# Prompt attention: turning the probabilities by a product with a diagonal matrix of reciprocal sums

**Profiler page.** The page is one execution under the profiler, slowest core; times in us unless marked ns, Lnnn a source line. Parts: engine busy times, 40 slices in busy tenths (PEclk is TensorE's granted clock), DMA queues, the critical chain, the costliest instruction groups (busy, mean ns, idle before and its releaser), DMA issues.

```text
span 1145.0 us, 13960 instructions
## 1 busy us (share of the span) xinstructions
PE 965.4 (84%) x5183; PEld 570.9 (50%) x5183; DVE 408.9 (36%) x888; ACT 232.8 (20%) x502; POOL 98.3 (9%) x162
## 2 busy tenths in 40 slices
PE   7999989999899999998999930887777687656995
PEld 6777757777676655556864520222222233222441
DVE  0212586565332465653114461111111111115464
ACT  0122111222240355553000010110100100011323
POOL 0121211212111000000000004000000000002000
PEclk9999989999999999999999955898989999877998
DMA  9668768979675211110486052699999999914000
GB/s 380 237 239 313 274 243 292 330 266 347 220 280 198 98 47 29 60 56 25 147 363 280 37 204 92 257 424 427 425 429 425 424 428 426 424 54 145 21 37 20
DMA packets 62366, 269.73 MB, mean 236 GB/s; under 512 B 8313, under 2 KB 8606, under 8 KB 51814
## 3 DMA queue, kind: packets, MB, share of 16 engines
q1 hardware_dynamic: 42694, 200.20, 44.5%
q0 software_dynamic: 11840, 40.46, 9.6%
q10 hardware_dynamic: 7776, 28.32, 6.5%
HBM read 249.87 MB, written 19.08 MB: 235 GB/s over the span
## 4 chain that ended last, share of the span: by engine, by line
PE 69%; DMA 16%; DVE 7%; ACT 2%; issue 2%; SPq 1%; POOL 1%; ACTq 0%; DVEq 0%; POOLq 0%
PE ps L662 16%; DMA arena<-in_wexp 13%; PE ps L1031 9%; PE ps L1086 5%; PE ps L950 5%; PE ps L988 5%; PE ps L788 4%; PE ps L824 3%; PE ps L750 3%; PE ps L655 3%; PE ps L721 2%; PE ps L1048 2%; DMA arena<-in_state 2%; PE ps L857 2%; PE ps L848 1%
## 5 line engine op out<-in xcount | busy, mean ns | idle before, releaser
L662 PE MATMUL ps<-arena 128*128 128x260 f32 x960 | 224.3, 390 | 6.2 <-DMA arena<-in_w 6.2
L662 PEld LDWEIGHTS ps<-arena 128*128 128x128 f32 x960 | 181.4, 193 | 41.4 <-issue 8.5
L1031 PE MATMUL ps<-arena 128*64 128x512 f32 x576 | 144.1, 658 | 45.7 <-DMA arena<-in_wexp 33.9
L1031 PEld LDWEIGHTS ps<-arena 128*64 128x64 f32 x576 | 48.0, 151 | 130.4 <-issue 112.5
L1370 DVE SCALAR_TENSOR_TENSOR arena<-arena,vec 128x512 f32<-128x512 f32 x120 | 81.9, 745 | 0.0
L1840 POOL DMA_DIRECT2D arena<-in_kv x96 | 51.9, 541 | 284.8 <-issue 278.8
L1048 PE MATMUL ps<-arena 128*64 128x512 f32 x288 | 65.8, 598 | 9.3 <-DVE arena L1774 9.3
L1772 DVE TENSOR_TENSOR arena<-ps,arena 128x256 f32<-128x256 f32 x18 | 7.6, 425 | 184.3 <-ACT arena L1266 184.3
L1086 PE MATMUL ps<-arena 128*128 128x512 f32 x128 | 57.6, 609 | 4.7 <-ACT arena L1305 4.7
L988 PE MATMUL ps<-arena 128*128 128x512 f32 x128 | 55.5, 593 | 1.8 <-DVE arena L1624 1.8
L950 PE MATMUL ps<-arena 128*128 128x260 f32 x256 | 56.3, 383 | 0.7 <-issue 0.7
(11 more groups left out here) (266 smaller groups left out, 1070.6 us busy)
## 6 DMA issues: line engine op xcount, KB each, us to landing
arena<-in_wexp SPq DMA_DIRECT2D x36, 2048.0 KB, 21.5
arena<-in_kv SPq DMA_DIRECT2D x160, 272.0 KB, 8.8
arena<-in_wexp SPq DMA_DIRECT2D x36, 1024.0 KB, 24.1
arena<-in_kv POOLq DMA_DIRECT2D x96, 272.0 KB, 7.1
arena<-in_w ACTq DMA_DIRECT2D x36, 512.0 KB, 7.2
y_scratch<-arena ACTq DMA_DIRECT2D x18, 512.0 KB, 9.6
arena<-in_wpair SPq DMA_DIRECT2D x8, 640.0 KB, 3.9
y_scratch<-arena SPq DMA_DIRECT2D x1, 4096.0 KB, 13.8
```

The source lines that it names most:

```text
L662: y = mm(ps[:, b + h, 0:TH], w[:, k], xT[:, k, h * TH:(h + 1) * TH], start=(k == 0), stop=(k == KD - 1))
L1031: y = mm(ps[64 * x:64 * x + 64, 2, :], xgT[:, k, 64 * x:64 * x + 64], w[:, x, k * 512:(k + 1) * 512], start=(k == 0), stop=(k == KD - 1))
```

**Starting point.**

| what | value |
|---|---|
| median of three runs | 1147.64 us (1145.86 to 1148.41) |
| the profiled execution | 1146.75 us, span 1145.0 us |
| TensorE products busy | 965.4 us, 84% of the span |
| VectorE busy | 408.9 us, 36% |
| ScalarE busy | 232.8 us, 20% |
| granted clock, 384 to 526 us where looked at | 1.00 |
| granted clock, 526 to 528, 528 to 530, 530 to 532 us | 0.85, 0.50, 0.80 |
| granted clock, 532 to 540 us | 1.00 |

**Computes.**

```python
def mla_prompt_attend(q_lat, q_rope, c_kv, k_rope):
    ...
    for i in range(s_len // Q_BLOCK):
        q0, q1 = i * Q_BLOCK, (i + 1) * Q_BLOCK
        s = latent_scores(q_lat[:, q0:q1], q_rope[:, q0:q1], c_kv[:, :q1], k_rope[:, :q1])
        mask = pos[None, :q1] <= pos[q0:q1, None]
        p = jax.nn.softmax(jnp.where(mask, s, NEG_INF), axis=-1).astype(c_kv.dtype)
        outs.append(jnp.einsum('bhqk,bkl->bqhl', p, c_kv[:, :q1]))
```

**Modification.** VectorE no longer scales the tile of probabilities. It multiplies the identity matrix by the column of reciprocal sums, which gives a diagonal matrix of 128 x 128 per query tile, in a buffer of its own. In place of the turn against the identity, TensorE makes an ordinary product of the unscaled block with that diagonal matrix.

```diff
+A_DG = A_PRB + 2 * 1280
+assert A_DG + 8 * P <= A_WUQ and A_PAIR + 2 * PAIRW <= A_HT
...
+        dg = at(A_DG, 8 * P).rearrange("p (x i q) -> p x i q", x=2, i=4)
...
-                            y = tr(ps[:, bank, c0 + j * P:c0 + (j + 1) * P],
-                                   prob[:, x, POFF[i] + j * P:POFF[i] + (j + 1) * P], ident)
+                            y = mm(ps[:, bank, c0 + j * P:c0 + (j + 1) * P],
+                                   prob[:, x, POFF[i] + j * P:POFF[i] + (j + 1) * P], dg[:, x, i], start=True, stop=True)
...
-                    q = prob[:, x, POFF[i]:POFF[i] + (i + 1) * P]
-                    v.tensor_scalar(q, q, rr[:, x, i:i + 1], None, ALU.mult).then_inc(s_pr, 1)
+                    v.tensor_scalar(dg[:, x, i], ident, rr[:, x, i:i + 1], None, ALU.mult).then_inc(s_pr, 1)
```

More of the change, by code:

```diff
@@ L163 @@
 A_PRB = A_V + 2 * NPR
-assert A_PRB + 2 * 1280 <= A_WUQ and A_PAIR + 2 * PAIRW <= A_HT
+A_DG = A_PRB + 2 * 1280
+assert A_DG + 8 * P <= A_WUQ and A_PAIR + 2 * PAIRW <= A_HT
 A_PT = A_WUQ
```

**Outcome.** The kernel now needs 1.2% more time.

The changed kernel took 1160.89 us (median of 4, 1160.18 to 1162.11) against 1147.18 us (median of 4, 1145.86 to 1148.41) for the kernel before, timed with it: a ratio of 1.0121, 95% interval 1.0103 to 1.0138. It is slower by some 13.7 us, and 11.4 us above the upper end of the range that was forecast. The profiled span is 1158.4 us, 13.4 longer.

A forecast was written before the change was run, and what follows sets the result against it. TensorE was taken to set the pace in the prompt attention; 0.4 us of added products minus 0.2 to 0.3 us gained at the last head meant no measurable change: 1147.5 us, range 1145.0 to 1149.5.

The forecast's parts named there:

- the price of a product: Prompt attention, TensorE: 160 full products in place of turns cost 2.5 ns more each, about 0.4 us on the path.
- What bounds the stage: Prompt attention: TensorE sets the pace; the 18.7 us chain per pair of heads is TensorE except 0.70 us of VectorE.
- The saving on VectorE: VectorE's scaling in prompt attention: some 0.4 us saved per head, 6 us in all, nearly all off the path.
- The last heads: Last head of prompt attention: its largest tile ready about 0.2 us earlier, its second part perhaps 0.1 us.
- The strongest rival, a clock kept up by full products: Last values step: full products keep the clock up, 1.6 us come back, time 1145.0 us; chance of faster 0.15.

**Why the prediction was wrong.**

The prediction was no change, 1147.5 us with a range up to 1149.5; the change cost 13.7 us.

**The step that failed: the price of a product.** It was put as "the value projection's sixteen products of the same shape ... took 1.78 us, 111 ns each", so 160 products would cost only 2.5 ns more than turns, 0.4 us in all. The sixteen were records, and the code behind that line makes eight products (four key tiles times two halves of the latent): a float32 product of 128 columns is two records of 111 ns, 223 ns in all, where a turn is one of 109. The term should have been 160 x 114 ns, 18.2 us. The changed kernel's trace has 320 records on the product's line, where the turn had 160; with the product put in alone, against the identity and with VectorE's scaling kept, the kernel took 1160.28 us, as slow as the whole change. **That second record of each float32 product, on an engine that sets the pace, is the main cause: ten blocks of a head took 2.23 us in place of 1.09.** The trace of before held it already: sixteen records for eight products in the code.

**What bounds the stage: right up to the last three heads.** The forecast had TensorE setting the pace, and in the middle of the stage the chain of waits is TensorE but for 0.7 us per pair. The added time is on the path in full there: 1.14 us per head for thirteen heads, 14.8 us. Issuing every turn twice instead, which adds no product and changes no other engine's work, took 1160.42 us.

**The saving on VectorE buys nothing in the middle of the stage: right.** VectorE's scaling shrank from 24.8 us (four shapes, 7.8 + 6.7 + 5.7 + 4.6) to 18.3 us, 6.5 us and not 6; with and without that saving the ratios of the kernel with the product to the kernel before are 1.0121 (1.0103 to 1.0138) and 1.0110 (1.0093 to 1.0127), with intervals that overlap.

**The last heads: right that they are an exception, with the larger effect overlooked.** The forecast took the gain there to be a diagonal that is ready 0.2 to 0.3 us earlier. It is worth less: with the product alone and VectorE's scaling kept, TensorE waited 0.50 us for the last head, with the diagonal 0.37, and from the first scores of the last pair to the next stage it took 19.10 us against 19.03. What the forecast did not have is that the blocks of the last three heads, 30 x 0.114 = 3.4 us more work, filled gaps of TensorE and that a dip of the clock did not come. TensorE's timeline of the kernel before, 513 to 533 us (start us, us, what, idle before in brackets; line 848, after the change 850, makes the blocks, 857 or 859 the values, 950 or 952 is the next stage):

```profile
517.77 2.37 PE L857 MATMUL ps<-arena 128*64 128x512 f32 x16 [1.11 <-DVE arena L1549]
...
525.13 0.66 PE L848 MATMUL ps<-con,arena 128*128 128x128 f32 x4 [1.54 <-DVE arena L1540]
526.08 0.85 PE L848 MATMUL ps<-con,arena 128*128 128x128 f32 x6 [0.29 <-ACT arena L1205]
527.61 3.94 PE L857 MATMUL ps<-arena 128*64 128x512 f32 x16 [0.69 <-ACT arena L1205]
532.30 0.90 PE L950 MATMUL ps<-arena 128*128 128x260 f32 x3 [0.75 <-issue]
```

And of the kernel after, 527 to 547 us:

```profile
533.08 2.37 PE L859 MATMUL ps<-arena 128*64 128x512 f32 x16 [0.69 <-ACT arena L1207]
...
540.41 2.55 PE L850 MATMUL ps<-arena 128*128 128x128 f32 x20 [0.37 <-DVE arena L1541]
543.65 2.37 PE L859 MATMUL ps<-arena 128*64 128x512 f32 x16 [0.69 <-ACT arena L1207]
546.77 0.46 PE L952 MATMUL ps<-arena 128*128 128x260 f32 x1 [0.74 <-issue]
```

The waits in brackets ahead of the turns and values sum to 3.63 us before and 1.75 after: 1.88 us of gaps were filled. The last values step fell from 3.94 to 2.37 us, 1.57 us back. Together that is the 3.4 us. In the kernel before, products in the last three heads alone left the length of this end at 19.1 us.

**The strongest rival, a clock kept up by full products: half right.** The last values step did shorten from 3.94 to 2.37 us, at a granted clock of 1.00, but the same happened when turns were issued twice, and the 1.6 us are small beside 18.2.

The sum by the traces: the next stage begins 14.5 us later (532.30 against 546.77), that is 14.8 for the thirteen heads, less 0.24 by which the profiled execution was ahead when the first pair began, less 0.13 at the end of the stage. At 1046 us, behind the expert stage with its waits for weights, 13.6 of the 14.5 are left. In the traces of the three experiments that kept float32 (products alone, every turn twice, products in three heads) the same stretch was shorter too, by 0.9 to 1.4 us, however much or little they added; so the 0.9 is not put down to the product, and its cause stays open.

**What to carry to other kernels.**

Before a price per instruction is read from a row, hold its count against the products that the code makes: a float32 product shows as two records, a turn as one, and so their records look alike (275 and 273 ns, 111 and 109 ns of pace) while the products cost twice as much. In float32, folding a scaling into a turn is free only if TensorE has time to spare; where it sets the pace, VectorE's work that it takes over was free already. With the probabilities and the diagonal in bfloat16 the same fold took 1141.27 us, 0.6% less than the kernel before. At the end of a stage, where another engine's chain sets the pace, the same added work can cost nothing.

**What the runs showed of the hardware.**

A record's price depended on the type and kind: at a granted clock of 1.00, 128 columns took 56 ns as a bfloat16 product, 109 ns as a float32 turn and 223 ns in two records as a float32 product. I had not expected the bfloat16 product to cost half a turn.

At the end of the stage the clock stayed up in the runs that gave TensorE more to do there, whether it turned or multiplied. The views are 3 us windows over TensorE's last values step (start:end, length, busy with count, granted clock, DMA share, GB/s); first the kernel before:

```profile
528.00:531.00 3.00, 3.00 (x12) 0.53 0.00 0
```

the kernel after:

```profile
542.60:545.60 3.00, 2.31 (x16) 1.00 0.01 3
```

every turn issued twice:

```profile
535.40:538.40 3.00, 3.00 (x23) 1.00 0.01 3
538.40:541.40 3.00, 2.47 (x23) 1.00 0.02 5
541.40:544.40 3.00, 2.31 (x17) 1.00 0.01 3
```

and the bfloat16 product, which has the least work there:

```profile
515.00:518.00 3.00, 1.29 (x12) 1.00 0.01 3
518.00:521.00 3.00, 1.28 (x12) 0.79 0.01 3
521.00:524.00 3.00, 3.00 (x10) 0.50 0.02 5
524.00:527.00 3.00, 2.26 (x11) 0.50 0.17 49
```

The granted clock fell from 1.00 (2.4 GHz) to 0.50 (1.2 GHz) behind the stretches in which TensorE stood still longest: in the bfloat16 kernel it was busy 2.57 of 6 us from 515 to 521 us. That kernel's last values step took 4.53 us against 2.31 in the middle of its stage, and the 256 records of the next stage that follow took 58.37 us against 56.36 in the kernel before: faster blocks cost it some of their gain at the end. With turns issued twice the clock stayed at 1.00 from 384 to 546 us. The Trainium skill, page "TensorE: Matmul & The Clock Gate", section "Part 4: PE-mode transpose", says that the full clock doesn't engage for transposes; the trace with doubled float32 turns disagrees, as the clock stayed at 1.00 there with no other work added, where it had fallen to 0.50 before, and the measurement decides.
